# Earlier weight loads in the second merge, a filled gap and a spread step in the sparse attention, and another form of softplus in the stick-breaking attention

**Profile.** The page is one execution under the profiler, slowest core; times in us unless marked ns, Lnnn a source line. Parts: engine busy times, 40 slices in busy tenths (PEclk is TensorE's granted clock), DMA queues, the critical chain, the costliest instruction groups (busy, mean ns, idle before and its releaser), DMA issues.

```text
span 3038.9 us, 48286 instructions
## 1 busy us (share of the span) xinstructions
PE 2783.0 (92%) x20208; PEld 1536.1 (51%) x20438; DVE 1478.1 (49%) x2420; ACT 1162.4 (38%) x2091; POOL 1065.4 (35%) x934
## 2 busy tenths in 40 slices
PE   7899997998998989999888998999999999997997
PEld 3554464574445634445545454554444677673443
DVE  8851514314984433131477564773347455554212
ACT  4223313436883354242577432222235212325221
POOL 3203311111120037523577434778322112322661
PEclk9899998998998999999999999999999999998999
DMA  3632110020130154313000211222022112116322
GB/s 137 117 90 99 69 46 32 32 84 14 57 104 32 56 197 161 114 45 111 19 25 19 73 49 45 77 77 97 22 80 83 47 37 89 34 37 241 112 91 83
DMA packets 122458, 230.56 MB, mean 76 GB/s; under 512 B 15936, under 2 KB 37056, under 8 KB 122240
## 3 DMA queue, kind: packets, MB, share of 16 engines
q1 hardware_dynamic: 101504, 189.70, 19.1%
q10 hardware_dynamic: 20736, 37.76, 3.4%
HBM read 162.79 MB, written 63.44 MB: 74 GB/s over the span
## 4 chain that ended last, share of the span: by engine, by line
PE 56%; DVE 7%; ACT 6%; POOL 3%; issue 2%; DMA 1%; SPq 0%; DVEq 0%; POOLq 0%; ACTq 0%
PE bank L600 39%; DVE arena L2367 1%; PE bank L603 1%; PE bank L3000 1%; PE bank L1958 1%; DVE arena L2375 1%; ACT arena L2346 1%; PE bank L2993 1%; PE bank L1940 1%; PE bank L2531 1%; PE bank L2521 1%; PE bank L2983 1%; PE bank L560 1%; POOL arena L631 1%; DVE arena L3602 1%
## 5 line engine op out<-in xcount | busy, mean ns | idle before, releaser
L600 PE MATMUL bank<-arena 128*128 128x512 bf16 (+1 forms) x7803 | 1771.1, 384 | 69.6 <-ACT arena L657 16.5
L600 PEld LDWEIGHTS bank<-arena 128*128 128x128 bf16 (+2 forms) x8016 | 781.9, 99 | 1035.5 <-issue 97.6
L631 POOL TENSOR_TENSOR arena<-arena 128x512 bf16<-128x512 f32 (+2 forms) x364 | 489.0, 1366 | 1140.1 <-ACT arena L622 1139.9
L657 ACT ACTIVATE arena<-bank 128x512 f32<-128x512 f32 x144 | 85.4, 593 | 487.2 <-PE bank L600 479.0
L622 ACT ACTIVATE arena<-arena 128x512 bf16<-128x512 f32 (+2 forms) x364 | 204.7, 613 | 3.8 <-DMA arena<-in_dense 3.3
L2367 DVE TENSOR_SCALAR arena<-arena 128x512 f32<-128x512 f32 x72 | 58.5, 842 | 139.7 <-ACT arena L2332 139.4
L603 PE MATMUL bank<-arena 128*128 128x256 bf16 (+1 forms) x1152 | 121.8, 269 | 0.0
L852 DVE SCALAR_TENSOR_TENSOR arena<-arena,bank 128x512 f32<-128x512 f32 x80 | 54.4, 685 | 128.1 <-PE bank L600 105.1
L603 PEld LDWEIGHTS bank<-arena 128*128 128x128 bf16 x1152 | 110.4, 98 | 11.3
L882 POOL TENSOR_TENSOR arena<-arena 128x512 f32<-128x512 f32 x64 | 80.9, 1266 | 60.0 <-DVE arena L850 44.6
L1460 DVE TENSOR_TENSOR arena<-arena 128x16 f32<-128x16 f32 (+9 forms) x182 | 97.0, 533 | 6.4
(11 more groups left out here) (401 smaller groups left out, 3850.7 us busy)
## 6 DMA issues: line engine op xcount, KB each, us to landing
arena<-in_dense SPq DMA_DIRECT2D x356, 256.0 KB, 2.8
gates_first<-arena ACTq DMA_DIRECT2D x72, 256.0 KB, 2.0
arena<-gates_first SPq DMA_DIRECT2D x36, 512.0 KB, 5.2
gates_second<-arena ACTq DMA_DIRECT2D x72, 256.0 KB, 2.0
arena<-gates_second SPq DMA_DIRECT2D x36, 512.0 KB, 4.6
arena<-in_xT SPq DMA_DIRECT2D x16, 512.0 KB, 4.5
y_first<-arena SPq DMA_DIRECT2D x2, 2048.0 KB, 8.4
arena<-y_first SPq DMA_DIRECT2D x8, 512.0 KB, 6.4
```

Source lines behind the costliest of these rows:

```text
L600: op = e.matmul(out, w[:, a, own, u.m0:u.m0 + u.mw], k.operand(u.src, b, kk, u.n), start=kk + n == 0, stop=kk == u.kt - 1 and n == 2)
L631: e.tensor_tensor(w[:, 1, ks, :], k.staged(t, half), w[:, 0, ks, :], ALU.subtract).then_inc(*k.up("weight_low", i, half))
L657: e.activation(k.gate_out[:, slot, :], ps, ACT.Copy).then_inc(*done)
```

**Old kernel.**

| what | before |
|---|---|
| median of three runs | 3039.21 us |
| profiled execution | 3040.16 us, span 3038.9 us |
| TensorE busy | 2783.0 us (92%) |
| VectorE busy | 1478.1 us (49%) |
| ScalarE busy | 1162.4 us (38%) |
| GpSimd busy | 1065.4 us (35%) |
| mean granted TensorE clock | 0.964 of full |

**Computes.**

```python
# block 1, third mixer: 4 heads of 128, queries in 8 blocks of 128
rel = relu(einsum('bthd,bsd->bths', qi, ki)); score = einsum('bth,bths->bts', w, rel)
score = where(causal, score, -inf)
_, sel = top_k(score, 256)                      # per query
p = softmax(q . k[sel] / sqrt(128)); out = p @ v[sel]
# block 2, first mixer: 8 heads of 64
z = q . k / 8
log_keep = where(s < t, log_sigmoid(-z), 0)     # log_sigmoid(-z) = -softplus(z)
after = reverse_cumsum(log_keep) - log_keep
att = where(s < t, exp(log_sigmoid(z) + after), 0); out = att @ v
# merge of a block
merged = sum_i sigmoid(gate_i) * ((y_i * silu(z_i)) @ w_i); x = x + merged @ w_out
```

**Modification.**

- Second merge: the unit "open" stands before the second group of branch units instead of the fourth.
- Sparse attention, start: one gate tile (eight dense steps) is taken from the end of the list of gates and put between the key projection and the queries; all engines run it while the norms of the compressed queries are made.
- Sparse attention, search: 88 dense steps run beside the search instead of 92. The settling step is in four parts, each followed by one round of the attention of block 0 and one dense step. The masks of blocks 0 and 1 are made ahead of the search, and the attention of these blocks is handed out one round at a time beside settling and the selection of block 2. The settling step's scratch is in other rooms.
- Since the eight filled steps come out of the same gates, the first merge begins with one gate tile left instead of two.
- Stick-breaking attention: before, ScalarE copied z out of PSUM, VectorE capped it at 30, ScalarE took exp and log(1+x), and VectorE took the larger of z and that. Now VectorE copies z out of PSUM, ScalarE takes |z|, exp(-|z|) and log(1+x), and VectorE forms max(z, 0) + that in one operation.

```diff
         self.channel_tile("dk", "h1", "w_in", G0 + QR, 0)
+        self.gate_tiles(1, "w_in", gates[18:19], (4, 5))
         self.channel_tile("dqi", "cq", "w_qidx", 0, 0, kt=2, ncol=512)
         self.channel_tile("dq", "cq", "w_uq", 0, 0, kt=2, ncol=512)
-        self.gate_tiles(1, "w_in", gates[18:], (4, 5))
+        self.gate_tiles(1, "w_in", gates[19:], (4, 5))
...
         for g in range(4):
-            if g == 3:
+            if g == 1:
                 self.units.append(Unit("open", 0, "", [], "", 1))
             self.branch_tiles(2, g, 0, "w_out_sb_2", 4, narrow=g < 3)
...
-DSA_TOK, DSA_Q = ("dk", (0, 1)), ("dq", (3, 1))
+DSA_TOK, DSA_FILL, DSA_Q = ("dk", (0, 1)), 8, ("dq", (3, 1))
...
-SEARCH_STEPS = [92 * (i + 1) // 32 - 92 * i // 32 for i in range(32)]
+SEARCH_STEPS = [88 * (i + 1) // 32 - 88 * i // 32 for i in range(32)]
+SETTLE_PARTS = 4
...
-    order, attention = [], []
+    order = [("chosen", b) for b in range(SEARCHED[0])]
     for bit, dense in zip(range(31, -1, -1), SEARCH_STEPS):
         order += [("bit", bit), ("dense", dense)]
-    order.append(("settle",))
-    for b in range(NB):
-        for part in range(SELECT_PARTS if b in SEARCHED else 0):
+    attention = attend_rounds(0)
+    for part in range(SETTLE_PARTS):
+        order.append(("settle", part))
+        order += [("attend",) + x for x in attention.pop(0)]
+        order.append(("dense", 1))
+    for b in range(1, SEARCHED[0]):
+        attention += attend_rounds(b)
+    for b in SEARCHED:
+        for part in range(SELECT_PARTS):
             order.append(("select", b, part))
             if attention:
                 order += [("attend",) + x for x in attention.pop(0)]
             order.append(("dense", 1))
-        if b not in SEARCHED:
-            order.append(("chosen", b))
         for x in attention:
             order += [("attend",) + y for y in x]
         attention = attend_rounds(b)
...
     yield DSA_TOK
+    yield DSA_FILL
     for j in range(2):
         for g in range(2):
...
+    yield DSA_FILL
     for j in range(2):
         for g in range(2):
             e.wait_ge(*k.at("d_tensor", "cq", j, g))
...
     yield DSA_TOK
+    yield DSA_FILL
     cq = k.src["cq"]
     for j in range(2):
         e.wait_ge(*k.at("d_scalar", "cq_high", j))
...
+    yield DSA_FILL
     for g in range(2):
         e.wait_ge(*k.at("d_tensor", "ki", g))
...
+    elif part < 3:
+        above = s.next.bitcast(F32)
+        e.wait_ge(*k.at("d_search", "next", 0))
+        for b in SEARCHED[0:3] if part == 1 else SEARCHED[3:]:
+            col = slice(b, b + 1)
+            if b > SEARCHED[1]:
+                e.wait_ge(*k.at("d_search", "above", b - 2))
+            scratch = (s.rank, s.equal)[b % 2]
+            e.tensor_scalar(scratch[:, 0:(b + 1) * P], s.score[b], above[:, col], 0.0, ALU.is_lt, ALU.add,
+                            accum_out=s.below[:, col]).then_inc(*k.up("d_search", "above", b))
+    else:
+        e.wait_ge(*k.at("d_search", "above", NB - 1))
...
-            views = two_banks(k, e, ("s_z", n), ("s_scalar", "z", n))
...
         if 1 in steps:
             n = steps[1]
             for par in PARS:
-                if n >= 4:
-                    e.wait_ge(*k.at("s_vector", "A", n - 4, par))
-                e.wait_ge(*k.at("s_tensor", "z", n, par))
-                e.activation(s.z[:, n % 4, par], k.bank("s_z", n, par), ACT.Copy).then_inc(*k.up("s_scalar", "z", n, par))
+                lg = s.lg[:, n % 2, par]
+                if n >= 2:
+                    e.wait_ge(*k.at("s_vector", "sp", n - 2, par))
+                e.wait_ge(*k.at("s_vector", "z", n, par))
+                e.activation(lg, s.z[:, n % 4, par], ACT.Abs).then_inc(*k.up("s_scalar", "abs", n, par))
             for par in PARS:
                 lg = s.lg[:, n % 2, par]
-                e.wait_ge(*k.at("s_vector", "capped", n, par))
-                e.activation(lg, lg, ACT.Exp).then_inc(*k.up("s_scalar", "exp", n, par))
+                e.wait_ge(*k.at("s_scalar", "abs", n, par))
+                e.activation(lg, lg, ACT.Exp, scale=-1.0).then_inc(*k.up("s_scalar", "exp", n, par))
             for par in PARS:
...
         if 1 in steps:
             n = steps[1]
             for par in PARS:
-                if n >= 2:
-                    e.wait_ge(*k.at("s_vector", "sp", n - 2, par))
-                e.wait_ge(*k.at("s_scalar", "z", n, par))
-                e.tensor_scalar(s.lg[:, n % 2, par], s.z[:, n % 4, par], STICK_CAP, None, ALU.min).then_inc(
-                    *k.up("s_vector", "capped", n, par))
+                if n >= 4:
+                    e.wait_ge(*k.at("s_vector", "A", n - 4, par))
+                e.wait_ge(*k.at("s_tensor", "z", n, par))
+                e.tensor_copy(s.z[:, n % 4, par], k.bank("s_z", n, par)).then_inc(*k.up("s_vector", "z", n, par))
...
-                e.tensor_tensor(s.sp[:, n % 2, par], s.z[:, n % 4, par], s.lg[:, n % 2, par], ALU.max).then_inc(
-                    *k.up("s_vector", "sp", n, par))
+                e.scalar_tensor_tensor(out=s.sp[:, n % 2, par], in0=s.z[:, n % 4, par], scalar=0.0, in1=s.lg[:, n % 2, par],
+                                       op0=ALU.max, op1=ALU.add).then_inc(*k.up("s_vector", "sp", n, par))
```

More of the change, by code:

```diff
@@ L2107, in dve_dsa @@
         elif what == "settle":
-            dve_dsa_settle(k, e)
+            dve_dsa_settle(k, e, x[0])
         elif what == "select":
@@ L2185, in dve_dsa_bit, with dve_dsa_settle @@
     op.then_inc(*k.up("d_search", "tried", bit))
-def dve_dsa_settle(k, e):
+def dve_dsa_settle(k, e, part):
     s = k.dsa
[L2191 to L2214, removed]
@@ new lines, in dve_dsa_settle @@
+    if part == 0:
+        e.wait_ge(*k.at("d_search", "tried", 0))
+        e.tensor_scalar(s.over, s.bits, 31, 1, ALU.arith_shift_right, ALU.bitwise_or).then_inc(*k.up("d_search", "way"))
+        e.wait_ge(*k.at("d_search", "way"))
+        e.tensor_tensor(s.next, s.bits, s.over, ALU.add).then_inc(*k.up("d_search", "next", 0))
+    elif part < 3:
[10 more added lines that the diff above has]
+        e.wait_ge(*k.at("d_search", "above", NB - 1))
+        e.tensor_tensor(s.next, s.below, s.most_exact, ALU.is_le).then_inc(*k.up("d_search", "met"))
+        e.wait_ge(*k.at("d_search", "met"))
+        e.tensor_tensor(s.over, s.over, s.next, ALU.mult).then_inc(*k.up("d_search", "up"))
+        e.wait_ge(*k.at("d_search", "up"))
+        e.tensor_tensor(s.bits, s.bits, s.over, ALU.add).then_inc(*k.up("d_search", "exact"))
+        e.wait_ge(*k.at("d_search", "exact"))
+        e.tensor_scalar(s.over, s.bits, EXPONENT, None, ALU.bitwise_and).then_inc(*k.up("d_search", "exponent"))
+        e.wait_ge(*k.at("d_search", "exponent"))
+        e.tensor_scalar(s.below, s.over.bitcast(F32), 0.0, None, ALU.is_gt).then_inc(*k.up("d_search", "normal"))
+        e.wait_ge(*k.at("d_search", "normal"))
+        e.tensor_tensor(s.least, s.least, s.below, ALU.mult).then_inc(*k.up("d_search", "least"))
@@ L2259 @@
 STICK_STEPS = [40 * (i + 1) // len(STICK_ROUNDS) - 40 * i // len(STICK_ROUNDS) for i in range(len(STICK_ROUNDS))]
-STICK_CAP = 30.0
 PARS = range(2)
@@ L2287, in pe_stick @@
             b, j = STICK[n]
-            views = two_banks(k, e, ("s_z", n), ("s_scalar", "z", n))
+            views = two_banks(k, e, ("s_z", n), ("s_vector", "z", n))
             for g in range(4):
```

**Outcome.** Change in run time: -1.3%.

The changed kernel took 2999.78 us, the median of four runs (2997.88 to 3002.59), against 3039.32 us for the kernel before in the same comparison: a ratio of 0.9867 with a 95% interval of 0.9846 to 0.9889, or 39.5 us less. The profiled execution has a span of 2996.6 us, 42.3 us under that of before.

What follows compares the result with a forecast made beforehand. The prediction took TensorE, busy 92% of the span, as the bound, so only its idle time in four stages could be won back. Its terms, 9 + 9 + 5 - 7 + 18 = 34 us, gave 3005 us, between 2984 and 3026.

Steps and rivals of the forecast that it cites:

- stick-breaking attention: Stick-breaking rounds: VectorE copies z while ScalarE finishes the round before, one engine crossing fewer; at most 36 us, counted 18 us gained.
- the rounds that wait for GpSimd: Stick-breaking attention: TensorE's waits for GpSimd, 18.3 us in all, one place where the counted 18 us was expected.
- the prediction's premise that only idle time can be won back: Whole kernel: TensorE is busy 92% of the span, so the change can win back only its idle time.
- The start of the sparse attention: Sparse attention's start: eight dense steps, 10.6 us, cover TensorE's 9.3 us wait for normalised queries; 9 us gained.
- the first merge: First merge: 10.6 us of cover are gone, though loads into freed rooms can begin earlier; 7 us charged as loss.
- Settling: Sparse attention, 902 to 945 us: dense steps and block 0's attention beside settling, block 1's attention bare; 5 us gained.
- Second merge: Second merge: weights begun two groups ahead remove TensorE's 12.5 us wait; VectorE's evictions are the next limit; 9 us gained.
- The other side that was feared: Whole kernel: three setbacks leave only the start's 9 us, ending at about 3055 us; slower had chance 0.05.
- the whole lent cover of 10.6 us idle: First merge, feared case: all 10.6 us of lent cover show as idle time.
- VectorE pacing the stick: Stick-breaking attention, feared case: VectorE, now emptying PSUM too, makes each round 0.4 us longer, 14 us.
- ScalarE's merge work late: Second merge, feared case: earlier splits of weights delay ScalarE's merge work, so nothing is won there.

**Why the prediction was right, and where its sizes were off.**

The prediction named 3005 us, within 2984 to 3026; the kernel took 2999.78 us, 39.5 us under the kernel before, where 34 us had been counted. The stages and the waits named were the right ones. The largest size was met in part by luck, two were set 3 us too low and one 2 us too high.

- **Main cause: a round trip between two engines inside each round of the stick-breaking attention.** Before, ScalarE copied z, waited for VectorE to cap it, and then took the exp; the waits sum to 27.9 us. With only this dependency turned round in the kernel before (VectorE reads z first, now from PSUM, and ScalarE after it; kinds and number of operations unchanged), the stage fell from 232.4 to 214.4 us, to the tenth the changed kernel's, and the kernel took 3018.02 us. With the old softplus put back alone in the changed kernel the stage is 234.3 us and the kernel 3023.51 us. The prediction counted 18 us for this part, and the stage gave 18.0 us. The reason given was right: one crossing less, with VectorE ahead of ScalarE. That the size was met to the tenth is partly luck, since the prediction looked for it in TensorE's idle time, and there in the rounds that wait for GpSimd (18.3 us). That wait stayed, at 18.3 us with the dependency turned round and 17.6 us in the changed kernel. What shrank was TensorE's other waits, so that its idle time in the stage went from 38.9 to 26.1 us, and its busy time, by 5.2 us for the same 1615 recorded matmuls. So the prediction's premise that only idle time can be won back does not hold in full. It also left out that the cap held up VectorE's next operation, which feeds GpSimd: putting that operation ahead of the cap, with the trip kept, shortened the stage by 7.0 us.
- **The start of the sparse attention and the first merge.** Counted: 9 us won at the start by eight dense steps lent from the merge, 7 us lost in the merge. The wait of 9.3 us at the start is gone, as counted. The loss was set too high: the merge's two waits for its own tiles are 9.2 us, and 5.7 us with the fill undone, so 3.5 us. One reason shows in the traces: the first of these tiles came 18.4 us after the merge's first product, where it came 23.7 us after it in the kernel before. Undoing the fill alone cost 5.2 us, where 2 us net had been counted.
- **Settling.** Counted: 5 us, from TensorE's idle share in the stretch; the order of the sparse attention put back alone costs 8.2 us, and the traces show 7.8 us between the first score and the first logits of block 2. The term was mis-sized by 3 us. With the four dense steps beside settling the granted clock is 0.96 in the stretch where it was 0.75, and the matmuls behind the hole are shorter too: the 24 products with the values took 359 ns on average, and now 299 ns. The prediction had no term for that; how much of the 8.2 us it makes was not separated.
- **Second merge.** Counted: 9 us, as 12.5 us less a remainder for VectorE's evictions. The opening put back alone costs 7.2 us. The wait of 12.7 us at the first wide tile does go, but waits for evictions rise from 3.1 to 9.8 us. The cause named, evictions, is the place; the reason is one step before: ScalarE stands in its order before weights whose load takes 4.41 us after the last mixer's final sum, and the tanh that the evictions need is behind it.
- **The other side that was feared** (the whole lent cover of 10.6 us idle, VectorE pacing the stick, ScalarE's merge work late) came in only as the last of the three, and as a part of it. VectorE, which now empties PSUM in the stick, is busy 155.9 of 214.7 us there and waits 53.8 us in its rounds for TensorE's sums.

The single parts put back cost 23.7, 5.2, 8.2 and 7.2 us, 44.3 us together, more than the 39.5 us of the whole. The runs of one such kernel differ by 3 to 5 us, those of the kernel before by 7 to 12 us, and stages that a part does not touch by 2 to 3 us, so the sum says no more than that the four parts account for the gain within this scatter.

**What to carry to other kernels.**

In a pipeline over several engines, look inside one round for an engine that hands a value to another and needs it back at once: turn the hand-over round, so that the other engine reads the source first, before rewriting any arithmetic. When work is taken from one stage to fill another, price what the lender really shows as idle, not the whole work taken. An early load only pays as far as no in-order engine stands waiting for it: placing its first consumer behind that engine's urgent work should help, though it was not tried here.

**What the runs showed of the hardware.**

The same cap of 128x512 float32 values took 411 to 1417 ns on VectorE when it read SBUF (kernel before), and 675 to 692 ns when it read PSUM (the dependency turned round). The view of one source line, kernel before and then the turned kernel (min/median/max in ns):

```profile
L2367 DVE TENSOR_SCALAR arena<-arena x72: 411/828/1417, 1472.9 to 1689.2; 128x512 f32<-128x512 f32 x72
```

```profile
L2367 DVE TENSOR_SCALAR arena<-bank x72: 675/681/692, 1470.4 to 1669.8; 128x512 f32<-128x512 f32 x72
```

At its best the SBUF form is faster, but its spread lay in the trip, and the PSUM form has none. The Trainium skill, "SBUF — State Buffer", section "Who interferes with whom", says that VectorE's fast modes on SBUF lock a pair of ports shared with GpSimd, and that the second to come waits. The trace agrees: 19 of the 72 caps that read SBUF ran with no GpSimd instruction beside them, and they took 411 to 427 ns; the 53 with GpSimd at work during part or all of them took 426 to 1417 ns. Of the caps that read PSUM, 67 ran beside GpSimd's work, and none took more than 692 ns.
